# A two-block network on one core: the modulation's matrix-vector steps run beside the gate and up products, VectorE splits the down projection's weights, and loads are issued in another order

## The chip, the cores and the metric

The kernel is one program on one core of a Trainium2 chip. The metric is device time in microseconds (us) of one execution. In what follows PE is TensorE, DVE is VectorE, ACT is ScalarE, POOL is GpSimd and SP is SyncE, which in this kernel issues every DMA.

## The reference, cut to what matters

Two network blocks work on a stream `x` of 1024 positions by 1024 channels. The first block ends with a feed-forward part, and the second begins with a modulation whose vectors depend on `c` alone:

```
h2 = rms_norm(x, g_ffn)                                     # first block
x = x + (silu(h2 @ w_ffn_gate) * (h2 @ w_ffn_up)) @ w_ffn_down
c_act = silu(c)                                             # second block, c is [1, 1024]
shift, scale, gate = split(c_act @ ada_w[l] + ada_b[l], 3)  # l = 0, 1
shift, scale = split(c_act @ kv_ada_w + kv_ada_b, 2)        # for the shared keys and values
```

The hidden width is 2816, that is 22 tiles of 128. The three modulation matrices together are 1024 by 8192: eight column groups of 1024, each with eight row tiles of 128.

## The kernel before, in words

Every product runs in three passes. A float32 operand is split into a high part (`wh`, `gp`, `B2h`, a rounded copy made by ACT) and a low part (`wl`, `gq`, `B2l`, what the rounding left, made by DVE or POOL), and PE adds high times high, high times low and low times high.

**Gate and up stage** (`pe_ffn`, `dve_ffn`, `act_ffn`, `sp_ffn`). The loop runs over the 22 hidden tiles `f`. For each, a 2 by 2 block scheme with seven block products is used (`pe_pair`: P1, Q5, Q6, Q7, P2, P3, Q4 in that order, 12 matmuls each). DVE makes sums of weight blocks (`ws`) and the low parts (`wl`), and between them combines the products: U and V (`dve_uv`, after Q6 and Q5), c22 (after Q7), c12 (after P3), c21 (after Q4), and then the hidden tile (`dve_hidden`). PE adds P3 onto V and Q4 onto c22, so it waits for these two. SP stores each hidden tile to HBM (`hd`) and, behind that store in its queue, loads the gate and the up weights of the next tile but one in the four `raw` buffers.

In the order of DVE, `dve_w(key, 8)` at the head of the body of tile `f` makes the last three low parts of tile `f` and the first of tile `f + 1`. That one needs the gate weights of tile `f + 1`, which SP issued behind the store of hidden tile `f - 1`. `dve_w(key, 11)` then makes four sums and three low parts.

**Down stage** (`pe_down`). The hidden tiles come back from HBM (`gf<-hd`) in groups of 2, 4, 4, 4, 4 and 4. ACT and DVE split them (`act_down`, `dve_down`), and for each group `g` of the first five PE makes eight output tiles `j`, which DVE adds to `X[j]`. The last group belongs to the stage after it (`pe_join`), which is not changed. Weights of the down projection are loaded ahead by SP, their high part is made by ACT and their low part by POOL (`pool_ffn`).

**The modulation's steps** are 64: step `c` loads one 128 by 1024 tile of a modulation matrix (`sp_ada`, two buffers, a load waits for the step two before it), and DVE multiplies it with one column of `c_act` and adds it to an accumulator (`dve_ada`, the first of eight is a TENSOR_SCALAR). After each eight, PE sums the accumulator over the partitions with eight small matmuls (`pe_ada`) and DVE adds the bias. Before the change two steps follow each output tile of the down stage in SP's, DVE's and (each fourth tile) PE's order. The buffers are `tmp` tiles that the gate and up stage uses for the hidden tiles.

Nearly all instructions carry the line of a wrapper (L67 matmul, L73 activation, L76 tensor_tensor, L79 scalar_tensor_tensor, L82 tensor_scalar, L109 DMA), so that they are told apart by their tiles.

Of the kernel before, what the change touches and what calls it, by code (L numbers as in the profile page):

```python
# [14 lines left out]
NT = 8  # L15
# [129 lines left out]
class Net:  # L145
# [36 lines left out]
    def setup(self):  # L182
# [73 lines left out]
        self.ada = self.tmp[0:2]  # L256
        self.ada_acc = self.tmp[2:4]
# [1531 lines left out]
    def pe_down(self, e, name, g, W, rows, tiles, places, after=lambda t: None):  # L1789
        nk = len(tiles)  # L1790
        n = 1024 // nk
        acts = self.made(*zip(*places), [[("ghi", name, f), ("glo", name, f)] for f in tiles])
        for j in range(NT):
            if 128 * j % n == 0:
                u = self.unit((name, g, "w", j), self.w8(W, 128 * j, n, k0=rows, nk=nk))
            self.gemm(e, (name, g, j), u, acts, col0=128 * j % n, end=(128 * j + 128) % n == 0)
            after(8 * g + j)

    def pe_ffn(self, e):
# [11 lines left out]
        for f in range(2, self.NF):  # L1811
            self.pe_pair(e, ("ff", f), ws[0][f], ws[1][f], B)
        self.by = "pool"
        t = 0
        for g in range(5):
            if g == 2:
                self.drop(None, [MAIN + i for i in range(4)])
            self.pe_down(e, "down", g, A["w_ffn_down"][0], 128 * self.group(g)[0], self.group(g),
                         [self.GP[f] for f in self.group(g)], lambda t: self.pe_ada(e, t))
        self.drop("x", [])  # L1820

    def pe_ada(self, e, t):

        if t % 4 or not 4 <= t <= 32:
            return
        g = t // 4 - 1
# [10 lines left out]
    def sp_ffn(self, e):  # L1837
        self.sp_w(e, (("ff", 0), "begin"), 4)
        for f in range(self.NF):
            self.sp_w(e, ("ff", f), {0: 6, 21: 5}.get(f, 4))  # L1840
# [3 lines left out]
            if f >= 20:  # L1844
                self.sp_down(e, f - 20)
        self.sp_w(e, ("down", 0, "w", 0), 4)
        for j in range(NT):
            e.wait_ge(*self.at("prod", ("ff", 21), "P1" if j < 4 else "P2"))
            e.dma_start(self.X[j][:, :], self.xd[j * 128:j * 128 + 128, :]).then_inc(
                self.sig[f"xl{j}"].up(("x2", j)), 16)  # L1850
        for f in range(2, 6):
            self.sp_down(e, f)
        for g in range(5):
            for j in range(NT):
                if j in self.down_units(g)[1]:
                    self.sp_w(e, ("down", g, "w", j), 4)
                self.sp_ada(e, 8 * g + j)
            for f in self.group(g + 2) if g + 2 < 6 else ():
                self.sp_down(e, f)

    def sp_down(self, e, f):
        for event in self.down_free(f):
# [3 lines left out]
            self.sig[f"ld{f % 5}"].up(("hload", f)), 16)  # L1866

    def down_free(self, f):

        g = next(g for g in range(6) if f in self.group(g))  # L1870
        if g == 0:
            return self.set_done(self.B2)
        if g in (1, 2):
            return [("prod", ("ff", 21), "Q4")]
# [4 lines left out]
    def act_ffn(self, e):  # L1879
# [20 lines left out]
        for f in range(2, self.NF):  # L1900
# [5 lines left out]
            if f == 21:  # L1906
                self.act_down(e, 0)
            self.act_silu2(e, f)
        self.act_down(e, 1)
        self.act_w(e, ("down", 0, "w", 0))  # L1910
        for f in range(2, 6):
            self.act_down(e, f)
        for g in range(5):
            for j in self.down_units(g)[1]:
                self.act_w(e, ("down", g, "w", j))
            for f in self.group(g + 2) if g + 2 < 6 else ():
                self.act_down(e, f)
# [20 lines left out]
    def dve_ffn(self, e):  # L1938
# [21 lines left out]
        for f in range(2, self.NF):  # L1960
            key, (s, o) = ("ff", f), self.hidden_place(f)
            self.dve_w(e, key, 8)
            self.dve_uv(e, key, o)
            self.dve_c22(e, key, o)
            self.dve_w(e, key, 11)
            self.dve_c12(e, key, o, s[:, 512:1024])
            self.dve_c21(e, key, o)
            self.dve_hidden(e, f)
        for f in range(6):
            self.dve_down(e, f)  # L1970
        for g in range(5):
            for j in range(NT):
# [4 lines left out]
                self.dve_ada(e, 8 * g + j)  # L1977
            for f in self.group(g + 2) if g + 2 < 6 else ():
                self.dve_down(e, f)
# [23 lines left out]
    def pool_ffn(self, e):  # L2003
        self.pool_w(e, (("ff", 0), "begin"), 4)
        self.pool_w(e, ("ff", 0), 2)
        for g in range(5):
            for j in self.down_units(g)[1]:
                self.pool_w(e, ("down", g, "w", j))

    def sp_ada(self, e, t):
        for c in (2 * t, 2 * t + 1):
            if c >= 64:
                return
            A, g, k = self.A, c // 8, c % 8
            w, col = ((A["ada_w_2"][0], g), (A["ada_w_2"][1], g - 3), (A["kv_ada_w_2"], g - 6))[min(g // 3, 2)]
            e.wait_ge(*(self.at("adasum", c - 2) if c >= 2 else self.at("hid", 20)))
            e.dma_start(self.ada[c % 2][:, :], w[k * 128:k * 128 + 128, 1024 * col:1024 * col + 1024]).then_inc(  # L2020
                self.sig[f"ada{c % 2}"].up(("adaw", c)), 16)

    def dve_ada(self, e, t):
        vec = self.sig["vec"]
        if t % 4 == 2 and 6 <= t <= 34:
            g = t // 4 - 1
            b = (V_ADAB if g < 6 else V_KVB - 48) + 8 * g
            e.wait_ge(*self.at("prod", ("ada", g)))
            e.tensor_tensor(self.mod[:, 8 * g:8 * g + 8], self.ps(("ada", g))[:, 0:8], self.vec[:, b:b + 8],
                            ALU.add).then_inc(vec.up(("ada",), ("free", ("ada", g))), 1)  # L2030
        for c in (2 * t, 2 * t + 1):
            if c >= 64:
                return
# [4 lines left out]
            if c % 8 == 0:  # L2038
                e.wait_ge(*(self.at("prod", ("ada", c // 8 - 2)) if c >= 16 else self.at("hstored", 21)))
                e.tensor_scalar(acc[:, :], w[:, :], row, None, ALU.mult).then_inc(vec.up(("adasum", c)), 1)  # L2040
            else:
                e.wait_ge(*self.at("adasum", c - 1))
                e.scalar_tensor_tensor(out=acc[:, :], in0=w[:, :], scalar=row, in1=acc[:, :], op0=ALU.mult,
                                       op1=ALU.add).then_inc(vec.up(("adasum", c)), 1)

# [895 lines left out]
```

## Time and profile before

| what | value |
|---|---|
| median of 3 runs | 2813.74 us (2805.81 to 2814.65) |
| the profiled execution | 2809.06 us, its span 2807.2 us |
| PE busy in the span | 2614.6 us |
| gate and up stage, tiles 2 to 21, on PE | 944.5 to 1325.4 us |
| down stage (five groups) | 1325.4 to 1603.1 us |

Times are counted from the start of the span. A timeline row gives the start, the duration, the engine and the instruction with what it writes and reads, and in square brackets how long the engine had been idle and what ended that. A row of windows gives for each engine its busy time and the number of its instructions, then the granted clock of TensorE (1.00 is 2.4 GHz, 0.50 is 1.2 GHz), the share of the DMA engines that were busy and GB/s.

### The profile page before, as it was taken

What the parts mean: (1) busy time and instruction counts of PE and PEld (TensorE: products, weight loads), DVE (VectorE), ACT (ScalarE), POOL (GpSimd) and SP (SyncE); (2) the same over time, 40 slices, a digit from 0 to 9 for tenths busy, and PEclk for the clock granted to TensorE, in tenths of its full rate; (3) what the DMA queues carried; (4) which work ended last, traced back from release to release, by engine and by line L of the source; (5) the groups of instructions that cost most, each with busy time, mean ns of one, the idle gap of its engine ahead of it and who ended that gap; (6) DMA issues with size and microseconds to landing.
All of it is one profiled execution on the core that took longest, in us unless ns stands there. A gap on an engine that the chain in (4) does not pass through costs nothing. (4 is left out here: it accounts for less than half of the span.)

```text
span 2807.2 us, 31313 instructions
## 1 busy us (share of the span) xinstructions
PE 2614.6 (93%) x12184; PEld 2161.3 (77%) x12184; DVE 1551.1 (55%) x2668; ACT 945.9 (34%) x1653; POOL 802.8 (29%) x555
## 2 busy tenths in 40 slices
PE   5999999899998899999698978999999988999888
PEld 3888888678786788887577867888888866788877
DVE  5599999597426765665665474121313255007943
ACT  4432222577123323322111243222121245227742
POOL 2147422100442000000122244333342444323333
PEclk8999999999999999999798989999999998999999
DMA  4112333001353232233777321111111123332142
GB/s 158 42 38 61 90 94 108 14 1 61 129 180 104 68 90 85 73 90 106 269 229 227 114 60 38 53 38 53 45 53 45 53 62 112 120 98 72 50 143 98
DMA packets 247102, 254.33 MB, mean 91 GB/s; under 512 B 9544, under 2 KB 212780, under 8 KB 246956
## 3 DMA queue, kind: packets, MB, share of 16 engines
q1 hardware_dynamic: 246956, 252.34, 28.6%
q8 instruction: 98, 1.61, 0.2%
q14 instruction: 48, 0.39, 0.0%
HBM read 204.03 MB, written 47.22 MB: 90 GB/s over the span
## 5 line engine op out<-in xcount | busy, mean ns | idle before, releaser
L76 POOL TENSOR_TENSOR wl<-raw,wh 128x512 fp32r<-128x512 f32 (+1 forms) x354 | 467.2, 1340 | 1172.6 <-ACT wh L73 1172.4
L73 ACT ACTIVATE wh<-raw 128x512 fp32r<-128x512 f32 (+1 forms) x409 | 238.9, 621 | 382.7 <-PE ps L67 241.3
L73 ACT ACTIVATE tmp<-ps 128x1024 f32<-128x1024 f32 (+5 forms) x164 | 132.8, 812 | 526.8 <-PE ps L67 520.3
L67 PE MATMUL ps<-bh,wh 128*128 128x512 f32 x800 | 263.8, 401 | 24.6 <-POOL bl L76 9.3
L67 PE MATMUL ps<-bl,wh 128*128 128x512 f32 x800 | 259.6, 396 | 0.0
L67 PE MATMUL ps<-bh,wl 128*128 128x512 f32 x800 | 259.2, 395 | 0.0
L67 PE MATMUL ps<-B2h,wh 128*128 128x512 f32 x616 | 243.2, 395 | 14.9 <-DVE B2l L76 4.9
L67 PE MATMUL ps<-B2l,wh 128*128 128x512 f32 x616 | 241.7, 392 | 0.0
L67 PE MATMUL ps<-B2h,wl 128*128 128x512 f32 x616 | 241.6, 392 | 0.0
L67 PE MATMUL ps<-ah,wh 128*128 128x512 f32 (+1 forms) x608 | 191.6, 392 | 14.1 <-DVE xt L85 10.2
L67 PEld LDWEIGHTS ps<-bh,wh 128*128 128x128 f32 x800 | 153.3, 192 | 66.0 <-issue 21.7
L67 PE MATMUL ps<-al,wh 128*128 128x512 f32 (+1 forms) x608 | 190.4, 390 | 0.0
L67 PE MATMUL ps<-ah,wl 128*128 128x512 f32 (+1 forms) x608 | 190.4, 390 | 0.0
L67 PEld LDWEIGHTS ps<-bh,wl 128*128 128x128 f32 x800 | 153.5, 192 | 32.6
L67 PEld LDWEIGHTS ps<-bl,wh 128*128 128x128 f32 x800 | 153.7, 192 | 31.8 <-issue 0.5
L100 DVE MATCH_REPLACE8 sm<-m,sm 128x384 f32<-128x384 f32 (+2 forms) x192 | 166.5, 873 | 0.0
L97 DVE MAX8 m<-sm 128x8 f32<-128x384 f32 (+2 forms) x192 | 160.7, 877 | 0.0
L76 POOL TENSOR_TENSOR gl<-tmp,gh 128x1024 fp32r<-128x1024 f32 x32 | 76.7, 2397 | 273.2 <-ACT gh L73 273.2
L67 PE MATMUL ps<-gh,wh 128*128 128x512 f32 x448 | 150.0, 393 | 4.0 <-POOL gl L76 4.0
L73 ACT ACTIVATE tmp<-tmp,st 128x128 f32<-128x128 f32 (+7 forms) x224 | 135.6, 606 | 50.7 <-DVE st L82 48.8
L67 PEld LDWEIGHTS ps<-B2h,wh 128*128 128x128 f32 x616 | 116.9, 190 | 43.5 <-issue 11.8
L67 PE MATMUL ps<-gl,wh 128*128 128x512 f32 x448 | 149.1, 391 | 0.0
(227 smaller groups left out, 5245.0 us busy)
## 6 DMA issues: line engine op xcount, KB each, us to landing
tmp<-in_ada_w SPq DMA_DIRECT2D x48, 512.0 KB, 4.1
raw<-in_w_in SPq DMA_DIRECT2D x37, 512.0 KB, 4.5
raw<-in_a_w_in SPq DMA_DIRECT2D x32, 512.0 KB, 3.9
raw<-in_w_ffn_gate SPq DMA_DIRECT2D x24, 512.0 KB, 4.5
hd<-tmp SPq DMA_DIRECT2D x22, 512.0 KB, 3.3
gf<-hd SPq DMA_DIRECT2D x22, 512.0 KB, 7.5
raw<-in_w_ffn_down SPq DMA_DIRECT2D x21, 512.0 KB, 5.2
raw<-in_a_w_out SPq DMA_DIRECT2D x20, 512.0 KB, 3.4
```

Of the source, the lines that this page charges most:

```text
L67: return self.e.matmul(*a, **k) if self.e else Ins()
L73: return self.e.activation(*a, **k) if self.e else Ins()
L76: return self.e.tensor_tensor(*a, **k) if self.e else Ins()
L97: return self.e.max(*a, **k) if self.e else Ins()
L100: return self.e.match_replace(*a, **k) if self.e else Ins()
```

## The change

The 64 modulation steps leave the down stage. They now run in the bodies of the hidden tiles 2 to 17, four each, at four places of DVE's order: behind `dve_w(key, 8)`, behind `dve_uv`, behind `dve_w(key, 11)` and behind `dve_c21`. Their loads stand in SP's order between the weight loads of a tile and the store of its hidden tile. PE's eight sums stand behind P1 of the tiles 4, 6, ... 18. Buffers and accumulators are tiles 4 to 7 of the main area in place of `tmp`.

In the down stage DVE instead of POOL makes the low parts of the weights. The splits of the hidden tiles of a group stand between the additions of the group before (`down_step`), those of the first six tiles in and behind the bodies of the hidden tiles 20 and 21. SP loads the hidden tiles 0 and 1 once the last modulation sum is through PE, tiles 2 to 9 and `X` as soon as single products of the last hidden tile have read the memory that they take, and the later groups at fixed places between the weight loads.

```diff
         self.GF = [m(f"gf{i}", i) for i in low]
-        self.ada = self.tmp[0:2]
-        self.ada_acc = self.tmp[2:4]
+        self.ada = [m(f"ada{i}", 4 + i) for i in range(2)]
+        self.ada_acc = [m(f"adacc{i}", 6 + i) for i in range(2)]
...
         self.by = "dve"
         for f in range(2, self.NF):
-            self.pe_pair(e, ("ff", f), ws[0][f], ws[1][f], B)
-        self.by = "pool"
-        t = 0
+            self.pe_pair(e, ("ff", f), ws[0][f], ws[1][f], B, {"P1": lambda: self.pe_ada(e, f)})
         for g in range(5):
             if g == 2:
                 self.drop(None, [MAIN + i for i in range(4)])
             self.pe_down(e, "down", g, A["w_ffn_down"][0], 128 * self.group(g)[0], self.group(g),
-                         [self.GP[f] for f in self.group(g)], lambda t: self.pe_ada(e, t))
+                         [self.GP[f] for f in self.group(g)])
+        self.by = "pool"
...
-        if t % 4 or not 4 <= t <= 32:
+    def pe_ada(self, e, f):
+
+        if f % 2 or not 4 <= f <= 18:
             return
-        g = t // 4 - 1
+        g = f // 2 - 2
...
     def sp_ffn(self, e):
         self.sp_w(e, (("ff", 0), "begin"), 4)
         for f in range(self.NF):
-            self.sp_w(e, ("ff", f), {0: 6, 21: 5}.get(f, 4))
+            self.sp_w(e, ("ff", f), {0: 6, 21: 6}.get(f, 4))
+            if f == 1:
+                self.sp_ada(e, 0)
+                self.sp_ada(e, 1)
+            for c in self.ada_steps(f):
+                self.sp_ada(e, c + 2)
+            if f == 20:
+                for i in self.group(0):
+                    self.sp_down(e, i)
+            if f == 21:
+                for j in range(4):
+                    self.sp_x(e, j, "P1")
+                for i in self.group(1):
+                    self.sp_down(e, i)
+                for j in range(4, NT):
+                    self.sp_x(e, j, "P2")
+                self.sp_w(e, ("down", 0, "w", 0), 4)
             e.wait_ge(*self.at("hid", f))
             e.dma_start(self.hd[f * 128:f * 128 + 128, :], self.hidden_place(f)[1][:, :]).then_inc(
                 self.sig[f"st{f % 2}"].up(("hstored", f)), 16)
-            if f >= 20:
-                self.sp_down(e, f - 20)
-        self.sp_w(e, ("down", 0, "w", 0), 4)
-        for j in range(NT):
-            e.wait_ge(*self.at("prod", ("ff", 21), "P1" if j < 4 else "P2"))
-            e.dma_start(self.X[j][:, :], self.xd[j * 128:j * 128 + 128, :]).then_inc(
-                self.sig[f"xl{j}"].up(("x2", j)), 16)
-        for f in range(2, 6):
-            self.sp_down(e, f)
         for g in range(5):
-            for j in range(NT):
-                if j in self.down_units(g)[1]:
-                    self.sp_w(e, ("down", g, "w", j), 4)
-                self.sp_ada(e, 8 * g + j)
-            for f in self.group(g + 2) if g + 2 < 6 else ():
-                self.sp_down(e, f)
+            for j in self.down_units(g)[1]:
+                self.sp_w(e, ("down", g, "w", j), 4)
+                loads = {(0, 4): self.group(2), (2, 0): self.group(3), (3, 0): self.group(4), (3, 4): self.group(5)}
+                for f in loads.get((g, j), ()):
+                    self.sp_down(e, f)
+
+    def sp_x(self, e, j, read):
+
+        e.wait_ge(*self.at("prod", ("ff", 21), read))
+        e.dma_start(self.X[j][:, :], self.xd[j * 128:j * 128 + 128, :]).then_inc(
+            self.sig[f"xl{j}"].up(("x2", j)), 16)
...
-            self.sig[f"ld{f % 5}"].up(("hload", f)), 16)
+            self.sig[f"ld{f % 8}"].up(("hload", f)), 16)
...
         if g == 0:
-            return self.set_done(self.B2)
+            return [("prod", ("ada", 7))]
         if g in (1, 2):
-            return [("prod", ("ff", 21), "Q4")]
+            return [("prod", ("ff", 21), ("Q6", "P3")[g - 1])]
...
             if f == 21:
-                self.act_down(e, 0)
+                for i in (2, 3):
+                    self.act_down(e, i)
             self.act_silu2(e, f)
-        self.act_down(e, 1)
-        self.act_w(e, ("down", 0, "w", 0))
-        for f in range(2, 6):
-            self.act_down(e, f)
+            if f == 20:
+                for i in (0, 1):
+                    self.act_down(e, i)
+        for i in (4, 5):
+            self.act_down(e, i)
+        self.act_w(e, ("down", 0, "w", 0), 8)
         for g in range(5):
-            for j in self.down_units(g)[1]:
-                self.act_w(e, ("down", g, "w", j))
-            for f in self.group(g + 2) if g + 2 < 6 else ():
-                self.act_down(e, f)
+            for j in range(NT):
+                if j in self.down_units(g)[1]:
+                    self.act_w(e, ("down", g, "w", j))
+                for i in self.down_step(g, j):
+                    self.act_down(e, i)
+
+    def down_step(self, g, j):
+
+        return self.group(g + 1)[j - 2:j - 1] if 1 <= g and 2 <= j <= 5 else ()
...
         for f in range(2, self.NF):
             key, (s, o) = ("ff", f), self.hidden_place(f)
             self.dve_w(e, key, 8)
+            steps = self.ada_steps(f)
+            self.dve_ada(e, steps[:1])
             self.dve_uv(e, key, o)
+            self.dve_ada(e, steps[1:2])
             self.dve_c22(e, key, o)
             self.dve_w(e, key, 11)
+            self.dve_ada(e, steps[2:3])
             self.dve_c12(e, key, o, s[:, 512:1024])
+            self.dve_mod(e, f)
+            if f == 21:
+                for i in (2, 3):
+                    self.dve_down(e, i)
             self.dve_c21(e, key, o)
+            self.dve_ada(e, steps[3:4])
             self.dve_hidden(e, f)
-        for f in range(6):
-            self.dve_down(e, f)
+            if f == 20:
+                for i in (0, 1):
+                    self.dve_down(e, i)
+        for i in (4, 5):
+            self.dve_down(e, i)
         for g in range(5):
             for j in range(NT):
                 e.wait_ge(*self.at("prod", ("down", g, j)))
                 e.wait_ge(*(self.at("fx", g - 1, j) if g else self.at("x2", j)))
                 e.tensor_tensor(self.X[j][:, :], self.X[j][:, :], self.ps(("down", g, j)), ALU.add).then_inc(
                     vec.up(("fx", g, j), ("free", ("down", g, j))), 1)
-                self.dve_ada(e, 8 * g + j)
-            for f in self.group(g + 2) if g + 2 < 6 else ():
-                self.dve_down(e, f)
+                if j in self.down_units(g)[1]:
+                    self.dve_w(e, ("down", g, "w", j))
+                for i in self.down_step(g, j):
+                    self.dve_down(e, i)
...
     def pool_ffn(self, e):
         self.pool_w(e, (("ff", 0), "begin"), 4)
         self.pool_w(e, ("ff", 0), 2)
-        for g in range(5):
-            for j in self.down_units(g)[1]:
-                self.pool_w(e, ("down", g, "w", j))
...
+    def ada_steps(self, f):
+        return range(4 * f - 8, 4 * f - 4) if 2 <= f <= 17 else range(0)
+
+    def sp_ada(self, e, c):
+        if c >= 64:
+            return
+        A, g, k = self.A, c // 8, c % 8
+        w, col = ((A["ada_w_2"][0], g), (A["ada_w_2"][1], g - 3), (A["kv_ada_w_2"], g - 6))[min(g // 3, 2)]
+        for event in [("adasum", c - 2)] if c >= 2 else self.set_done(self.B2):
+            e.wait_ge(*self.at(*event))
+        e.dma_start(self.ada[c % 2][:, :], w[k * 128:k * 128 + 128, 1024 * col:1024 * col + 1024]).then_inc(
+            self.sig[f"ada{c % 2}"].up(("adaw", c)), 16)
...
+    def dve_mod(self, e, f):
+        if f % 2 or not 4 <= f <= 18:
+            return
+        g = f // 2 - 2
+        b = (V_ADAB if g < 6 else V_KVB - 48) + 8 * g
+        e.wait_ge(*self.at("prod", ("ada", g)))
+        e.tensor_tensor(self.mod[:, 8 * g:8 * g + 8], self.ps(("ada", g))[:, 0:8], self.vec[:, b:b + 8],
+                        ALU.add).then_inc(self.sig["vec"].up(("ada",), ("free", ("ada", g))), 1)
...
-         + [f"{n}{i}" for n in ("st", "ld") for i in range(5)] + [f"os{i}" for i in range(4)])
+         + [f"st{i}" for i in range(5)] + [f"ld{i}" for i in range(8)] + [f"os{i}" for i in range(4)])
```

## Rows read from the trace of the kernel before

**Rows 1.** The page: span of the execution.
```profile
span 2807.2 us, 31313 instructions
```

**Rows 2.** Windows: gate and up, the down stage, its beginning and its end.
```profile
1040.00:1100.00 60.00, 60.00 (x266) 49.70 (x265) 37.14 (x55) 17.74 (x31) 0.00 (x0) 1.00 0.28 81
1325.40:1352.90 27.50, 15.24 (x48) 11.49 (x48) 10.29 (x10) 6.85 (x8) 3.62 (x3) 0.72 0.83 324
...
1325.40:1603.10 277.70, 235.16 (x993) 192.75 (x994) 161.26 (x135) 42.92 (x57) 55.74 (x36) 0.88 0.65 216
1580.00:1602.70 22.70, 22.70 (x102) 18.77 (x100) 4.88 (x4) 2.53 (x4) 5.81 (x5) 1.00 0.14 47
```

**Rows 3.** Waits of the down stage: engine and tile, released by; total us, times, longest.
```profile
PE ps L67 <- DVE tmp L79: 30.3, 7, 13.9
...
DVE tmp L79 <- DMA tmp<-in_ada_w: 25.8, 24, 2.0
...
DVE tmp L79 <- DMA tmp<-in_kv_ada_w: 13.7, 10, 3.0
```

**Rows 4.** Timeline of DVE at the end of the down stage: additions to X.
```profile
1581.37 1.22 DVE L76 TENSOR_TENSOR X<-X,ps 128x1024 f32<-128x1024 f32 x1 [4.14 <-PE ps L67]
...
1603.12 1.22 DVE L76 TENSOR_TENSOR X<-X,ps 128x1024 f32<-128x1024 f32 x1 [4.22 <-PE ps L67]
```

**Rows 5.** Timeline of DVE over one hidden tile of the gate and up stage.
```profile
1096.87 0.69 DVE L76 TENSOR_TENSOR tmp<-tmp,ps 128x512 f32<-128x512 f32 x1 [2.03 <-PE ps L67]
1097.69 1.22 DVE L79 SCALAR_TENSOR_TENSOR tmp<-tmp,tmp 128x1024 f32<-128x1024 f32 x1
...
1104.49 0.69 DVE L76 TENSOR_TENSOR wl<-raw,wh 128x512 fp32r<-128x512 f32 x1 [3.06 <-ACT wh L73]
1105.10 1.41 DVE L76 TENSOR_TENSOR tmp<-tmp,ps 128x512 f32<-128x512 f32 x2
1107.82 0.69 DVE L76 TENSOR_TENSOR tmp<-tmp,ps 128x512 f32<-128x512 f32 x1 [1.31 <-PE ps L67]
...
1111.56 1.28 DVE L76 TENSOR_TENSOR wl<-ws,wh 128x512 fp32r<-128x512 f32 x2
1113.19 0.69 DVE L76 TENSOR_TENSOR tmp<-tmp,ps 128x512 f32<-128x512 f32 x1 [0.35 <-PE ps L67]
1115.91 0.69 DVE L76 TENSOR_TENSOR tmp<-tmp,ps 128x512 f32<-128x512 f32 x1 [2.03 <-PE ps L67]
```

**Rows 6.** Timeline of SP in the same tile: store of a hidden tile, then a gate load.
```profile
1098.94 0.34 SPq L109 DMA_DIRECT2D hd<-tmp  x1
1099.33 0.43 SPq L109 DMA_DIRECT2D raw<-in_w_ffn_gate  x1
```

**Rows 7.** Timeline of ACT: high part of a gate tile just loaded, this tile and another.
```profile
1103.83 0.63 ACT L73 ACTIVATE wh<-raw 128x512 fp32r<-128x512 f32 x1 [3.12 <-DMA raw<-in_w_ffn_gate]
...
1123.67 0.63 ACT L73 ACTIVATE wh<-raw 128x512 fp32r<-128x512 f32 x1 [3.92 <-DMA raw<-in_w_ffn_gate]
```

**Rows 8.** Timeline of DVE in the down stage: modulation steps and their neighbours.
```profile
1354.76 1.28 DVE L79 SCALAR_TENSOR_TENSOR tmp<-tmp,cact,tmp 128x1024 f32<-128x1024 f32 x1
1355.96 1.21 DVE L76 TENSOR_TENSOR X<-X,ps 128x1024 f32<-128x1024 f32 x1
...
1402.44 0.75 DVE L82 TENSOR_SCALAR tmp<-tmp,cact 128x1024 f32<-128x1024 f32 x1
```

**Rows 9.** Timeline of PE: one modulation sum (eight matmuls, two records each).
```profile
1423.28 1.95 PE L67 MATMUL ps<-ones,tmp 128*128 128x1 f32 x16 [1.21 <-DVE tmp L79]
```

**Rows 10.** DMA issues: KB of each, median us from issue to landing.
```profile
tmp<-in_ada_w SPq DMA_DIRECT2D x48, 512.0 KB, 4.1
...
raw<-in_w_ffn_gate SPq DMA_DIRECT2D x24, 512.0 KB, 4.5
```

**Rows 11.** Timeline of ACT: hidden tiles 2 to 5, split as they land.
```profile
1345.63 1.06 ACT L73 ACTIVATE gp<-gf 128x1024 fp32r<-128x1024 f32 x1 [10.97 <-DMA gf<-hd]
...
1349.41 1.06 ACT L73 ACTIVATE gp<-gf 128x1024 fp32r<-128x1024 f32 x1 [0.17 <-DMA gf<-hd]
```

More of the change, by code:

```diff
@@ L1787, in down_units, with pe_down @@
         return n, [j for j in range(NT) if 128 * j % n == 0]
-    def pe_down(self, e, name, g, W, rows, tiles, places, after=lambda t: None):
+    def pe_down(self, e, name, g, W, rows, tiles, places):
         nk = len(tiles)
@@ L1796, in pe_down @@
             self.gemm(e, (name, g, j), u, acts, col0=128 * j % n, end=(128 * j + 128) % n == 0)
-            after(8 * g + j)
     def pe_ffn(self, e):
@@ L1818, in pe_ffn @@
             self.pe_down(e, "down", g, A["w_ffn_down"][0], 128 * self.group(g)[0], self.group(g),
-                         [self.GP[f] for f in self.group(g)], lambda t: self.pe_ada(e, t))
+                         [self.GP[f] for f in self.group(g)])
+        self.by = "pool"
         self.drop("x", [])
-    def pe_ada(self, e, t):
-        if t % 4 or not 4 <= t <= 32:
+    def pe_ada(self, e, f):
+        if f % 2 or not 4 <= f <= 18:
             return
-        g = t // 4 - 1
+        g = f // 2 - 2
         p, acc = self.take(e, ("ada", g), False), self.ada_acc[g % 2]
@@ L2005, in pool_ffn, with dve_ada @@
         self.pool_w(e, ("ff", 0), 2)
-        for g in range(5):
-            for j in self.down_units(g)[1]:
-                self.pool_w(e, ("down", g, "w", j))
[L2013 to L2023, printed above, removed]
-        vec = self.sig["vec"]
[L2025 to L2033, printed above, removed]
+    def ada_steps(self, f):
[9 more added lines that the diff above has]
+            self.sig[f"ada{c % 2}"].up(("adaw", c)), 16)
+    def dve_ada(self, e, steps):
+        vec = self.sig["vec"]
+        for c in steps:
             acc = self.ada_acc[c // 8 % 2]
@@ L2038, in dve_ada @@
             if c % 8 == 0:
-                e.wait_ge(*(self.at("prod", ("ada", c // 8 - 2)) if c >= 16 else self.at("hstored", 21)))
+                if c >= 16:
+                    e.wait_ge(*self.at("prod", ("ada", c // 8 - 2)))
                 e.tensor_scalar(acc[:, :], w[:, :], row, None, ALU.mult).then_inc(vec.up(("adasum", c)), 1)
```

## The prediction

> **What bounds the kernel now.** I read the page for the span [rows 1], then windows over the stages that the change touches, then the waits, and last the timelines of single engines. In the windows the gate and up stage is a wall: 60 us of PE in 60 us, at the full clock (1.00, that is 2.4 GHz), with DVE busy for 37.1 us of them and POOL for none [rows 2]. There PE sets the pace: the same combination follows itself after 1115.91 - 1096.87 = 19.04 us [rows 5], that is seven block products of 2.72 us (1115.91 - 1113.19). The down stage is different. It lasts 277.7 us and PE is busy for 235.2, at a mean clock of 0.88 [rows 2], so that 42.5 us are idle and many busy ones slow. The waits say why: PE stood 30.3 us for the accumulator of the modulation, in seven waits of which the longest took 13.9, and DVE in its turn stood 39.5 us for loads of modulation tiles [rows 3]. The rest lies at the beginning: from 1325.4 to 1352.9 PE does 15.2 us of work at a clock of 0.72 [rows 2], because hidden tiles 2 to 5 land only from 1345.6 to 1349.4 and their splits stand ahead of the first addition in DVE's order [rows 11].
>
> **What the down stage costs when nothing stands in its way.** It has 8 output tiles x (2 + 4 x 4) hidden tiles x 6 matmuls = 864 matmuls. At the stage's end, with the sums gone and the clock at 1.00, an output tile of 24 matmuls takes (1603.12 - 1581.37) / 4 = 5.44 us [rows 4]; 864 are 36 such, 195.8 us. Now it takes 277.7, so 81.9 us can go. Of these, eight sums of 1.95 us [rows 9], 15.6 us, are moved and not removed.
>
> **What can remain of it.** Stalls of the new order at the seam. The queues speak for a seamless one: tiles 0 and 1 can be loaded 19 us before they are needed. Tiles 2 to 5 are needed only after the 96 matmuls of group 0, 21.8 us into the stage. Behind the last raw loads come X 0 to 3 and tiles 2 to 5; eight transfers at the spacing in which four landed, (1349.41 - 1345.63) / 3 = 1.26 us [rows 11], are 10 us. If these can be issued at Q6 of tile 21, some 11 us before its end, they have landed about when the stage begins. DVE then holds c21 of the last tile behind the splits of tiles 2 and 3. PE needs the bank of c21 only at its fourth output tile (8.2 us in), and the bank of the first addition at its fifth (10.9 us in). In the groups of four, DVE has 8 additions, 8 low parts and 4 splits, 8 x 1.22 for the additions [rows 4], 8 x 0.61 for the low parts [rows 5] and 4 x 1.22 for splits of the additions' size, 19.5 us, under 43.5 us of PE, and with POOL's low parts gone from this stage, nothing waits for POOL. I take 2 us of stalls, with bounds of 0 and 12 (half of the 27.5 - 15.2 us idle at the beginning now, and the slow clock behind it).
>
> **What the moved steps cost in the gate and up stage.** On PE: the eight sums, 15.6 us, with nothing to hide them, since PE is full there. That is the lower bound. On DVE: four steps per tile. A step's duration is 1.28 us and the next instruction starts 1.20 us after it (1355.96 - 1354.76); the first of eight is a TENSOR_SCALAR of 0.75 us [rows 8], which saves 0.5 in every second tile. DVE has the time: 37.1 / 60 x 19.04 = 11.8 us busy per tile, plus 4 x 1.20 is 16.6. But it isn't free to use it, because the order closes a loop over the load of the gate weights: hidden tile stored, gate load issued behind it, landed, high part by ACT, low part by DVE, and then in DVE's order everything up to the next hidden tile. I add it up around one tile [rows 5 to 7]:
>
> from the low part of the fresh tile (1104.49) to U, 0.61; U and V, 1.34; c22, four sums and three low parts, 1107.82 to 1112.8, 4.95; c12, 0.61; c21, 0.61; the hidden tile, 1.23: together 9.35 us without waits. Four steps of 1.20 stand between these: 14.15 us (13.7 where one is the short one, with 0.07 for the bias; mean 13.9). From the end of the hidden tile to the store, 0.03; to the issue of the gate load, 0.39; to the high part, 1103.83 - 1099.33 = 4.50, in one tile 5.30 (1123.67, behind an issue 19.04 later), mean taken as 4.65; to the low part, 0.66. That is 5.7 us, and the loop is 19.65 us.
>
> PE's own mean with a sum in every second tile is 19.04 + 0.98 = 20.0 us. The loops are about equal. What decides is what the modulation's own transfers do to the gate load: the load that follows the fourth step is issued 1.2 us before the store, in the same queue, so that the gate load has one more transfer of 512 KB close ahead of it. At the spacing of 1.26 us [rows 11] it can cost from 0 to 1.26 us per tile. I take 0.5, since a modulation load lands 4.1 us after its issue [rows 10] and has a head start of 1.6 (1.2, 0.03 and 0.39). The loop is then 20.15 us, and 16 tiles grow by 16 x (20.15 - 19.04) = 17.8 us. PE's sums lie inside that, because the larger of two loops decides. Before they meet there is a slack: V is done at 1106.51 and P3, which adds onto it, starts at 1113.19 - 2.72 = 1110.47, 4.0 us later [rows 5]. Two steps move V, the fourth of the tile before (through the later store and load) and the first of this tile, 2.4 us together, and leave 1.6. At the head, the two first modulation loads stand before the store of hidden tile 1 and delay the gate load of tile 3 by up to 2 x 1.26 = 2.5 us, of which 1 us reaches PE. Growth of the stage: 19 us, with bounds of 15.6 (PE alone) and 16 x (20.9 - 19.04) + 3 = 33.
>
> The loads of the steps themselves are covered. A load is issued when the step two before it is done. Between a first and a third step of a tile lie 1.20 + 1.34 + 1.20 + 4.95 = 8.7 us, between a second and a fourth about the same, and a landing takes 4.1 [rows 10].
>
> The rows show that transfers issued together land 1.26 us apart [rows 11], and that one issued with a store just ahead of it takes 4.50 us [rows 6, 7]; they don't show one with a modulation load and a store ahead. The Trainium skill (DMA: Bandwidth & Descriptors, section "Two DMAs through the same engine are not ordered") states that within one queue of one DMA engine descriptors start in order. By this rule, which speaks against the change, the gate load begins only behind what is left of the modulation load, and the sum is that of the second rival below; if loads only overlapped, it would be that of the first. No run here shows which yet.
>
> **The sum.** -81.9 + 2 + 19 = -61 us on an execution of 2809.06 us: 2748 us. That execution lies 4.7 us under the median of the runs, so that the same difference from the median gives 2753. I forecast 2750 us.
>
> **The rivals.**
> PE alone sets the pace: the gate load isn't disturbed, the loop stays at 19.65 under PE's 20.0. For it: both numbers are so close. The stage grows by 15.6 and the sum is -66, 2743 us. Chance 0.2.
> The modulation load delays the gate load by its whole 1.26 us: loop 20.9, growth 33 at most, sum -81.9 + 2 + 33 = -47, 2762 us. For it: the loads go through one queue, and landed one behind the other where many stood in it [rows 11]. Chance 0.2.
> The seam stays a stall: tiles 2 to 5 come late all the same, since X and the weights crowd the same 20 us, and c21 and the first addition stand behind them on DVE. 12 us in place of 2: -51, 2758 us. Against it: group 0 gives 21.8 us of cover. Chance 0.1.
> The steps wait for their loads in their new place as in their old: DVE stood 39.5 us for 64 of them [rows 3], 0.6 us each, at most 3.0. In the gate and up stage every such wait lies in the loop, since DVE works in order. At 0.6 us the loop is 20.15 + 2.4 = 22.6 us, growth 58, sum -22, 2787 us. It turns to slower than before at 16 x (T - 19.04) + 1 > 79.9, T = 24.0, that is a wait of about 1 us per step; at the longest of 3.0 us T is 32.2 and the kernel takes 16 x 13.2 + 1 - 79.9 = 132 us more, 2941 us. Against it: the 8.7 us of lead. Chance 0.07, of which 0.04 with waits of over 1 us and slower.
> The forecast as it stands: 0.43.
>
> **How the numbers follow.** The three nearest cases lie from 2743 to 2762 us and with the spread of the runs (2805.8 to 2814.7) that is 2738 to 2772. The range reaches to the seam and the disturbed load together, and leaves out the waits per step: 2738 to 2774. Faster by over 0.3% (8 us, about what a measurement of this kernel can tell from no change) holds in all cases but the last: 0.94; same 0.02, slower 0.04.
>
> **What the profile of the changed kernel would show.** The down stage near 196 us with PE at a clock of 1.00 and no wait for an accumulator; POOL without low parts there. In the gate and up stage the period of two tiles near 40.3 us with steps, 38.1 in tiles 18 to 21; if PE waits there, it waits before P3 for V or before a sum for the fourth step, and ACT shows how long after its issue the gate load landed (4.5, 5.0 or 5.8 us). The prediction is wrong if DVE shows idle time ended by modulation loads in that stage, if the short waits of PE there take the granted clock down as those of the down stage went with 0.88, or if the first additions of the down stage come more than 12 us after its begin.

## The result and the profile after

The changed kernel takes 2777.55 us (median of 4 runs, 2773.63 to 2782.27), and the kernel before took 2809.77 us beside it on the same chip (4 runs, 2804.96 to 2814.65). The ratio is 0.9886, with a 95% interval from 0.9859 to 0.9913: faster by 32 us. The forecast was 2750 us with a range of 2738 to 2774. The direction was right; the gain is about half of the one forecast, and the time lies 3.6 us above the range.

The page of the changed kernel gives the span, and the DMA issues with their KB and the median us from issue to landing:

```profile
span 2774.3 us, 31328 instructions
...
ada<-in_ada_w SPq DMA_DIRECT2D x48, 512.0 KB, 3.5
...
raw<-in_w_ffn_gate SPq DMA_DIRECT2D x24, 512.0 KB, 6.0
```

The span shrank by 32.9 us [rows 1]. The gate load took 4.5 us before [rows 10] and takes 6.0 now. The windows over the two stages say where the time went:

```profile
944.50:1373.20 428.70, 413.24 (x1805) 338.46 (x1804) 298.29 (x414) 116.05 (x204) 0.00 (x0) 0.96 0.55 166
1373.20:1569.10 195.90, 195.90 (x866) 162.19 (x865) 91.25 (x93) 41.54 (x57) 6.32 (x5) 1.00 0.31 112
```

The second row is the down stage: 195.9 us in place of 277.7 [rows 2], with PE busy all the time, at the full clock. DVE's last additions there follow each other after 1569.27 - 1563.83 = 5.44 us, the same as in rows 4, and DVE waits for PE:

```profile
1563.83 1.22 DVE L76 TENSOR_TENSOR X<-X,ps 128x1024 f32<-128x1024 f32 x1 [3.08 <-PE ps L67]
1569.27 1.22 DVE L76 TENSOR_TENSOR X<-X,ps 128x1024 f32<-128x1024 f32 x1 [4.22 <-PE ps L67]
```

So the down stage is 81.8 us shorter. The first row is the gate and up stage, which took 1325.4 - 944.5 = 380.9 us before and takes 428.7 now: +47.8 us, where 19 were forecast. In it PE is idle for 428.7 - 413.24 = 15.5 us, and the mean granted clock is 0.96. The waits of that stage (us in total, times, longest):

```profile
ACT wh L73 <- DMA raw<-in_w_ffn_gate: 119.6, 19, 8.4
...
PE ps L67 <- DVE adacc L79: 9.7, 8, 1.3
...
PE ps L67 <- DVE tmp L76: 5.7, 5, 2.9
```

PE waits ahead of each of its eight sums, 1.2 us each, and 5.7 us more ahead of P3, for V. No row of this stage shows DVE waiting for a modulation tile.

The loop that sets the pace can be followed in three timelines. SP, with the last of four modulation loads issued 1.2 us before the store:

```profile
1142.96 0.33 SPq L109 DMA_DIRECT2D hd<-tmp  x1
1143.33 0.43 SPq L109 DMA_DIRECT2D raw<-in_w_ffn_gate  x1
...
1164.62 0.33 SPq L109 DMA_DIRECT2D hd<-tmp  x1
1164.99 0.43 SPq L109 DMA_DIRECT2D raw<-in_w_ffn_gate  x1
```

ACT, with the high part of that gate tile:

```profile
1149.87 0.63 ACT L73 ACTIVATE wh<-raw 128x512 fp32r<-128x512 f32 x1 [6.52 <-DMA raw<-in_w_ffn_gate]
```

DVE, from its low part to the hidden tile:

```profile
1150.53 0.69 DVE L76 TENSOR_TENSOR wl<-raw,wh 128x512 fp32r<-128x512 f32 x1 [5.79 <-ACT wh L73]
1151.14 1.28 DVE L79 SCALAR_TENSOR_TENSOR adacc<-ada,cact,adacc 128x1024 f32<-128x1024 f32 x1
...
1163.38 1.22 DVE L79 SCALAR_TENSOR_TENSOR tmp<-tmp,tmp 128x1024 f32<-128x1024 f32 x1
```

From issue to high part are 1149.87 - 1143.33 = 6.54 us, to the low part 0.66, along DVE to the end of the hidden tile (1163.38 + 1.22 = 1164.60) 14.07, to the next gate issue 0.39: 21.66 us. The forecast put 5.15 + 0.66 + 13.9 + 0.03 + 0.39 here; only the first term is far off. From the store of hidden tile 1 (947.22) to that of tile 17 (1295.75) a tile takes 21.8 us, where 20.15 were forecast.

PE meets this loop at its sums:

```profile
1163.51 1.95 PE L67 MATMUL ps<-ones,adacc 128*128 128x1 f32 x16 [1.23 <-DVE adacc L79]
...
1166.71 0.63 PE L67 MATMUL ps<-B2l,wh 128*128 128x512 f32 x1
1167.13 0.63 PE L67 MATMUL ps<-B2h,wl 128*128 128x512 f32 x1
```

The sum waits 1.23 us for the fourth step. A short time behind it, matmuls start 0.42 us apart in place of 0.227, that is at half the clock. Windows of this place, the wait's end with the sum, the four us behind it, and four us later (the column before the DMA share is the clock):

```profile
1163.40:1165.50 2.10, 1.99 (x17) 1.99 (x18) 2.10 (x4) 0.45 (x1) 0.00 (x0) 1.00 0.77 201
1165.50:1169.50 4.00, 4.00 (x11) 3.14 (x11) 0.90 (x2) 0.00 (x0) 0.00 (x0) 0.57 0.98 339
1172.00:1176.00 4.00, 4.00 (x19) 3.30 (x19) 3.73 (x5) 0.00 (x0) 0.00 (x0) 1.00 0.42 131
```

A clock of 0.57 over 4 us is a loss of 1.7 us. Behind six of the eight sums the windows show such a stretch, behind the last two about twice as long:

```profile
1252.00:1258.00 6.00, 6.00 (x16) 4.84 (x17) 0.94 (x2) 0.12 (x1) 0.00 (x0) 0.50 0.97 314
```

Behind the sums at 991.52 and 1121.06, which waited as long (1.26 and 1.24 us), the clock stays at 1.00.

The chain of waits over two tiles puts these together. The cycle is mixed: it runs through the gate load and DVE up to the fourth step, and from there through PE's sum and the six products behind it.

```profile
1143.33 6.51 DMA raw<-in_w_ffn_gate
1149.87 0.64 ACT wh L73
...
1162.26 1.21 DVE adacc L79
1163.47 0.04 issue
1163.51 20.04 PE ps L67 x88
...
1185.38 1.22 DVE tmp L79
1186.60 0.40 DVE wl L76
1187.00 6.54 DMA raw<-in_w_ffn_gate
```

From gate issue to gate issue 1187.00 - 1143.33 = 43.7 us for two tiles, where 2 x 19.04 = 38.1 were before and 40.3 forecast. SP's stores give the whole: from the store of hidden tile 1 to that of tile 17 are 348.5 us, where they were 1251.27 - 946.41 = 304.9. That is +43.7, of which 4.6 lie in the first of these 16 tiles, the one at the head (below). Another 0.8 us lie ahead of them and 3.3 behind them, where PE works through the slow clock behind the last sum; together these are the 47.8 of the windows.

### The profile page after: what moved, and what is told of

Its sections match the earlier page's. It is cut to its first block, busy times and chain, and to the rows that moved or that the text cites. A ratio compares the mean times of both kernels' runs of the same rounds, so it can differ in the third digit from the quotient of the medians.

```text
span 2774.3 us, 31328 instructions
## 1 busy us (share of the span) xinstructions
PE 2610.9 (94%) x12184; PEld 2155.5 (78%) x12184; DVE 1550.4 (56%) x2704; ACT 943.1 (34%) x1653; POOL 747.8 (27%) x519
## 4 chain that ended last, share of the span: by engine, by line
PE 69%; DVE 17%; ACT 6%; DMA 3%; issue 3%; POOL 1%; SPq 0%; DVEq 0%; POOLq 0%; ACTq 0%
PE ps L67 68%; ACT tmp L73 3%; DVE tmp L103 2%; DVE tmp L79 2%; DMA raw<-in_w_ffn_gate 2%; DVE tmp L76 2%; DVE adacc L79 1%; DVE wl L76 1%; DVE ws L76 1%; DVE ptl L79 1%; DVE p2l L76 1%; DVE st L82 1%; ACT bh L73 1%; PE ps L70 1%; DVE tmp L82 1%
## 5 line engine op out<-in xcount | busy, mean ns | idle before, releaser
L76 POOL TENSOR_TENSOR wl<-raw,wh 128x512 fp32r<-128x512 f32 (+1 forms) x328 | 426.2, 1321 | 1197.7 <-DVE gl L76 665.3
L67 PE MATMUL ps<-B2h,wh 128*128 128x512 f32 x616 | 250.2, 406 | 19.5 <-DVE tmp L76 9.9
```

What stands on the lines that cost most here:

```text
L67: return self.e.matmul(*a, **k) if self.e else Ins()
L76: return self.e.tensor_tensor(*a, **k) if self.e else Ins()
```

## The experiments

Each edit is made in the changed kernel unless it says otherwise. Medians are of 4 runs unless another number is given, ratios are to the kernel before on the same chip. The windows of the stage start at 944.50 us in every run, and PE is a few matmuls further or less far there: the changed kernel counts 1805 in the stage, e1 1813 and e4 1821. A matmul takes 0.227 us, so a difference between two stages is good to 2 to 4 us.

### e1_weights_first: every weight load one tile earlier

```diff
-            self.sp_w(e, ("ff", f), {0: 6, 21: 6}.get(f, 4))
+            self.sp_w(e, ("ff", f), 6)
```

> One edit on the changed kernel: in the gate and up stage SP issues the gate and up loads of tile f + 2 at the head of its order for tile f, as soon as the buffers are free, and no longer behind the store of hidden tile f. The stage (tiles 2 to 21 on PE) took 380.8 us before the change and 428.7 after it. Theory L (the loop over the gate load: hidden tile stored, gate load issued behind it, landed in 6.3 us, low part, DVE's order up to the next hidden tile, sets the period): with the load issued some 15 us earlier DVE no longer waits for it and PE alone sets the pace, 380.8 + 15.6 us of sums = 396 us, up to 410 where the clock still falls behind each sum; the time falls by 19 to 32 us to about 2747 to 2759 us. Rival S (PE's sums are the price: each with the wait ahead of it and the slow clock behind it costs 5 to 6 us whatever DVE does): the stage stays above 420 us and the time within 8 us of the changed kernel.

Measured: 2744.83 us (2743.49 to 2745.64), ratio 0.9778 (0.9759 to 0.9797). Windows over the two stages:

```profile
944.50:1340.90 396.40, 396.40 (x1813) 330.30 (x1812) 300.75 (x415) 116.21 (x204) 0.00 (x0) 1.00 0.56 181
1340.90:1536.80 195.90, 195.90 (x866) 162.20 (x865) 91.22 (x93) 41.08 (x57) 6.31 (x5) 1.00 0.30 110
```

SP issues a gate load at the same place of the cycle as before, behind a store and when a low part has freed its buffer, but what it loads is needed one tile later. DVE waits for PE again:

```profile
1113.48 1.41 DVE L76 TENSOR_TENSOR tmp<-tmp,ps 128x512 f32<-128x512 f32 x2 [3.99 <-PE ps L67]
```

The gate load still takes 5.8 us (the page's median), and it costs nothing. So the loop over the gate load was what set the pace, and PE's sums with their waits were not a price of their own: opening it takes the stage to 396.4 us, PE's own time with the sums, and takes 33 us off the kernel. All 64 steps and all of their loads are still in this stage.

### e2_sums_behind_q5: PE's sums one product later

```diff
-            self.pe_pair(e, ("ff", f), ws[0][f], ws[1][f], B, {"P1": lambda: self.pe_ada(e, f)})
+            self.pe_pair(e, ("ff", f), ws[0][f], ws[1][f], B, {"Q5": lambda: self.pe_ada(e, f)})
```

> One edit on the changed kernel: PE's eight modulation sums stand behind Q5 of their tile and not behind P1, 2.7 us later, so that the fourth step of the tile before is done when PE comes to the sum. Theory L: the waits ahead of the sums (1.2 us each) go, but DVE's loop over the gate load still sets the period, so the time falls by at most 8 us. Rival S: the wait ahead of the sum is what lets the clock fall to half behind it (about 3.4 us at half clock cost 1.7 us, eight times), so that wait and slow clock go together: the time falls by 8 x (1.2 + 1.7) = 23 us, and the granted clock of the stage is 1.00.

Measured: 2772.88 us (2762.45 to 2773.96), ratio 0.987 (0.9844 to 0.9896); the interval includes the ratio of the changed kernel. The waits ahead of the sums are gone, and longer ones for V stand in their place. The wait view of the stage:

```profile
PE ps L67 <- DVE tmp L76: 15.4, 6, 3.3
```

PE is idle as long as before this edit, and the clock still falls behind the longer waits (PE busy 408.6 us, 12.2 over the 396.4 of e1). Behind five of the six waits, those of 2.2 to 3.3 us, it falls with no sum near; behind the sixth, of 1.76 us, it doesn't, nor behind the four waits for V of 0.35 to 1.06 us in the changed kernel. A sum's place moves the wait but doesn't shorten the loop.

### e3_no_modulation_loads: no transfers of the steps but the first two

```diff
     def sp_ada(self, e, c):
-        if c >= 64:
+        if c >= 2:
             return
...
-            e.wait_ge(*self.at("adaw", c))
+            e.wait_ge(*self.at("adaw", c % 2))
```

> The changed kernel with the loads of the modulation steps 2 to 63 left out: all 64 steps work on the first two tiles, so the modulation's values are not those of the reference; DVE's and PE's work is the same. Theory T (it is the modulation's own transfers that stretch the gate load from 4.65 to 6.3 us after its issue): the gate load lands in 4.5 to 4.7 us again, the loop falls from 21.8 to about 20.2 us per tile and the stage by 16 x 1.6 = 26 us, to about 403 us, time about 2752 us. Rival (the gate load is stretched by the store and the up load, or by the time of its issue in SP's order): it still takes about 6.3 us and the time stays within 8 us of the changed kernel.

Measured: 2752.03 us (2751.31 to 2761.16), ratio 0.9812 (0.9787 to 0.9836). The gate load's median is back at 4.5 us, and the stage takes 407.3 us:

```profile
944.50:1351.80 407.30, 402.78 (x1813) 333.16 (x1813) 299.00 (x415) 117.11 (x204) 0.00 (x0) 0.99 0.31 96
```

So the transfers of the steps cost 428.7 - 407.3 = 21 us of the stage. 11 us above the 396.4 of e1 are left. 3.0 of them are PE's wait at the head, where the first two modulation loads still stand ahead of a gate load, and the clock is low behind it; 1.5 are three short waits ahead of sums, which remain with the steps' instructions in DVE's order.

### e4_fourth_load_behind_weights: which transfer it is

```diff
             for c in self.ada_steps(f):
-                self.sp_ada(e, c + 2)
+                if c > 0:
+                    self.sp_ada(e, c + 1)
```

Each modulation load stands one place later in SP's order. The one that stood 1.2 us ahead of the store now stands behind the weight loads of the next tile. The number of loads is the same.

> One edit on the changed kernel: of the four modulation loads of a tile, the one that waits for the fourth step stands behind the store of the hidden tile and behind the gate and up loads in SP's order, and no longer just ahead of them. Theory T (the one modulation load that is in flight when the gate load is issued stretches it): the gate load lands in about 4.65 us after its issue, as before the change, and the stage falls by 16 x 1.2 to 1.7 = 19 to 27 us, time 2750 to 2759 us. Rival (all modulation loads together, or something else, stretch it): still about 6.3 us, time within 8 us.

Measured: 2758.27 us (2754.61 to 2760.37), ratio 0.9823 (0.9799 to 0.9848). The timelines of SP and of ACT give issue and high part:

```profile
1158.45 0.43 SPq L109 DMA_DIRECT2D raw<-in_w_ffn_gate  x1
```

```profile
1162.91 0.63 ACT L73 ACTIVATE wh<-raw 128x512 fp32r<-128x512 f32 x1 [4.60 <-DMA raw<-in_w_ffn_gate]
```

That is 4.46 us, and the page's median is 4.5: as with no modulation loads at all. The delay of the gate load comes from that one transfer standing ahead of it. The stage:

```profile
944.50:1356.90 412.40, 407.80 (x1821) 336.72 (x1821) 300.70 (x418) 118.17 (x207) 0.00 (x0) 0.98 0.54 173
```

4.6 us of idle PE are left, 2.9 of them at the head and 1.6 in three short waits ahead of sums, and 407.80 - 396.40 = 11.4 us of longer busy time. Of that 1.8 are the eight matmuls more in the window, most of the rest is slow clock (0.98 of the stage). So with the gate load as fast as before the change, the stage is still 412.4 - 380.9 = 31.5 us longer than it was, where 19 were forecast.

### e10_fourth_load_and_q5: no wait ahead of a sum

The edits of e2 and e4 together.

> The kernel with the fourth modulation load behind the weights, with in addition PE's sums behind Q5 and not behind P1. In the former the stage took 412.4 us: 396.4 us of work at full clock, 4.6 us idle and 11.4 us in matmuls slowed by the lower clock, which it showed behind five sums or waits. Theory C (the clock falls to half where a sum follows a wait, be it of a quarter of a microsecond, and a sum alone or a wait alone does not do it): with the step before the sum long done, only the first tile's wait of 3 us stays, the stage falls to about 401 us and the time by about 11 us to 2747 us. Rival (a sum alone lets the clock fall): the stage stays at 410 us or more. The run with the weights first showed eight sums without a wait and a clock of 1.00, which speaks for C, but all its waits were gone at once.

Measured: 2748.56 us (2746.58 to 2750.13), ratio 0.9781 (0.9765 to 0.9798). The stage, and in PE's timeline its only wait in it:

```profile
944.50:1344.90 400.40, 397.45 (x1810) 330.62 (x1809) 299.09 (x415) 117.00 (x204) 0.00 (x0) 1.00 0.57 178
```

```profile
961.15 0.50 PE L67 MATMUL ps<-B2h,wh 128*128 128x512 f32 x1 [2.95 <-DVE tmp L76]
```

PE's busy time is 1 us over that of e1. Eight sums of 128x1 matmuls run here and in e1 without a fall of the clock; with a wait ahead of them (six of eight in the changed kernel) it falls. The sums alone don't do it.

### e9_before_weights_first: the same order of loads without the steps

In the kernel before:

```diff
-            self.sp_w(e, ("ff", f), {0: 6, 21: 5}.get(f, 4))
+            self.sp_w(e, ("ff", f), {20: 5, 21: 5}.get(f, 6))
```

> The kernel before with the gate and up loads issued at the head of a tile's order and not behind the store of the hidden tile, as in the first experiment. Theory L: before the change PE sets the pace and DVE had over 7 us of waits per tile, so the load's place costs nothing: within 6 us of before, the gate and up stage at 380.8 us. Rival: PE gains in that stage too (stage under 378 us).

Measured: 2809.13 us (10 runs, 2803.47 to 2812.09), ratio 0.9995 (0.9986 to 1.0005): no difference. Over the stretch of the stage in the kernel before, PE is never idle and makes the same 1681 matmuls:

```profile
944.50:1325.40 380.90, 380.90 (x1681) 315.34 (x1681) 229.36 (x340) 116.44 (x206) 4.89 (x4) 1.00 0.29 87
```

Where PE sets the pace the loop over the gate load has slack, and opening it gives nothing; the 33 us of e1 are what the loop had cost once the steps stood in it.

### e6_pool_splits: POOL makes the down stage's low parts again

```diff
+        self.by = "pool"
         for g in range(5):
...
         self.pool_w(e, ("ff", 0), 2)
+        for g in range(5):
+            for j in self.down_units(g)[1]:
+                self.pool_w(e, ("down", g, "w", j))
```

> Undoes one part on the changed kernel: POOL and not DVE makes the low parts of the down weights. The down stage took 195.9 us after the change, PE without a gap. Theory (the splitting engine was cover in the down stage once the modulation had left it; a POOL low part takes 1.3 us where DVE takes 0.61, eight per 43.5 us): the down stage stays within 2 us of 195.9 and the time within 8 us of the changed kernel. Rival (POOL's low parts, lengthened where DVE reads two tiles at once, come late for PE): the down stage takes 5 us or more longer.

Measured: 2775.97 us (2772.53 to 2777.33), ratio 0.9879 (0.9862 to 0.9895), and a stretch over the down stage in which PE is never idle and POOL has 51 us of work:

```profile
1370.00:1570.00 200.00, 200.00 (x884) 165.50 (x883) 79.16 (x62) 42.76 (x59) 50.98 (x38) 1.00 0.32 119
```

Moving the splits to DVE is worth nothing here: once the steps are gone, neither engine is near PE.

### e7_old_seam and e8_only_the_move

e7 gives the hidden tiles 0 to 5, `X` and the first weights of the down stage their old places in SP's, ACT's and DVE's order:

```diff
-            if f == 20:
-                for i in self.group(0):
-                    self.sp_down(e, i)
-            if f == 21:
-                for j in range(4):
-                    self.sp_x(e, j, "P1")
-                for i in self.group(1):
-                    self.sp_down(e, i)
-                for j in range(4, NT):
-                    self.sp_x(e, j, "P2")
-                self.sp_w(e, ("down", 0, "w", 0), 4)
...
+            if f >= 20:
+                self.sp_down(e, f - 20)
+        self.sp_w(e, ("down", 0, "w", 0), 4)
+        for j in range(NT):
+            self.sp_x(e, j, "P1" if j < 4 else "P2")
+        for f in range(2, 6):
+            self.sp_down(e, f)
```

e8 has the edits of e6 and of e7, so that of the change only the move of the steps is left.

> Undoes one part on the changed kernel: the loads of the first six hidden tiles and of X, and their splits on ACT and DVE, stand again in the order of before (tile 0 behind the store of tile 20, tile 1 behind that of 21, then X, then tiles 2 to 5). Theory (the old seam lost what PE did not do between 1325.4 and 1352.9: 15.2 us busy at clock 0.72 is 11 us of work in 27.5): the down stage takes 14 to 20 us longer than 195.9 and the time rises by as much, to about 2792 to 2798 us. Rival (the stall there came from the modulation's loads in the same queues): under 5 us.

> Undoes both, so that only the move of the modulation steps is left of the change (with the later groups' loads and splits at their new places). Theory: additive with the two before, 14 to 20 us slower than the changed kernel, so that the move brings 12 to 18 of the 32 us and the seam the rest. Rival (with both undone POOL's late low parts meet the late tiles): over 25 us slower, about the time of before.

Measured: e7 2792.75 us (2792.68 to 2800.51), ratio 0.9948 (0.9932 to 0.9965); e8 2795.64 us (2794.41 to 2800.22), ratio 0.9955 (0.994 to 0.9969). The stages of e7 in the windows, and in PE's timeline the first product of its down stage:

```profile
944.50:1378.30 433.80, 416.05 (x1811) 341.02 (x1810) 299.69 (x416) 115.31 (x203) 0.00 (x0) 0.96 0.52 156
1378.30:1588.60 210.30, 201.85 (x865) 165.86 (x866) 90.83 (x92) 42.60 (x57) 6.31 (x5) 0.96 0.34 122
```

```profile
1378.31 0.70 PE L67 MATMUL ps<-gp,wh 128*128 128x512 f32 x2 [3.37 <-DVE gq L76]
```

The down stage is 14.4 us longer than with the new order, by idle time and by a clock of 0.96, and the border comes later by a wait of 3.4 us and what else the last tiles lose. By the ratios the new seam is worth (0.9948 - 0.9886) x 2810 = 17 us. e8 and e7 are alike within their intervals, which agrees with e6. So of the 32 us gained, the move of the steps itself brings (1 - 0.9955) x 2810 = 13 us (9 to 17 by its interval), and the seam the rest.

## Why the prediction was right in part and wrong in part

**The down stage: right.** Forecast -81.9 + 2 us, measured -81.8; the count of 36 output tiles at 5.44 us gives the stage to 0.1 us, and the stalls were 0 of the 2 allowed. That the new order closes the seam is shown by e7. The cover named for it held: the rival in which the seam stays a stall is out.

**PE's sums: right.** 15.6 us forecast; e1, in which PE is never idle and never slow, is longer by 396.40 - 380.81 = 15.6. The kernel before, over the stage:

```profile
944.50:1325.40 380.90, 380.81 (x1681) 314.98 (x1679) 228.12 (x338) 117.45 (x203) 6.33 (x5) 1.00 0.29 87
```

That it agrees to a tenth is luck: the window of e1 holds 132 matmuls more, of which 128 are the sums, and a sum without a wait takes 1.84 us there and not 1.95.

**DVE's path along the loop: right.** 13.9 us forecast as the mean, 14.07 in the rows above, 1142.93 - 1129.33 = 13.6 in the tile ahead of it, which has the short step.

**Waits for the modulation loads: rightly held unlikely.** There is none in the stage, and the side on which the kernel gets slower falls with it.

**The gate load: the step that failed.** The prediction put it so: "At the spacing of 1.26 us [rows 11] it can cost from 0 to 1.26 us per tile. I take 0.5". Over 15 tiles with steps, from 971.42 to 1275.11, issue to high part takes 6.33 us on the mean (5.6 to 7.3) against the 4.65 of before: 1.7 us more, beyond the upper bound itself. The bound was drawn from landings of transfers that had queued up together [rows 11]. e4 shows that the single transfer issued 1.6 us ahead is the whole of it, by putting it elsewhere: 4.46. With the measured 1.7 in place of 0.5 the loop is 19.65 + 1.7 = 21.35 us. The Trainium skill (DMA: Bandwidth & Descriptors, section "Two DMAs through the same engine are not ordered") has descriptors start in order within a queue; the direction agrees with it. The size measured here, 6.54 - 4.65 = 1.9 us in the tile shown, is above the 1.26 us that the prediction worked out with that rule beside it.

**The clock: named, not priced.** The prediction listed a falling clock as something that would prove it wrong and gave it no term. PE's busy time in the changed kernel is 413.24 - 396.40 = 16.8 us above e1's, for eight matmuls fewer. That is as much as the idle time itself (15.5 us), and more than the 14.8 us by which the stage lies beyond the bound of 33.

**"The larger of two loops decides": too simple.** The loop over the load is the longer in an odd tile, PE with its sum in an even one, and the sum waits for the step in the odd tile, so that the two lengths stand in a row. With the forecast's landing and the full clock the mixed cycle would be 5.15 + 0.66 + 12.98 (low part to the start of the sum behind the fourth step) + 18.28 (sum and six products) + 3.45 (c21, fourth step, hidden tile, issue) = 40.5 us for two tiles; that alone is 0.2 us more than forecast. With a landing of 6.54 and PE's part at 20.04 it is the 43.7 measured. By terms, for this pair: landing +1.4, clock +1.8, order +0.2; eight like it would be 27 us. e4 says the same by experiment: a gate load of 4.5 us takes the stage from 428.7 to 412.4, half of the way to the 396.4 of e1. The other half stays, in the wait at the head, in short waits ahead of sums and in the clock behind both, so the mis-sized load alone doesn't explain the miss.

**The head.** One us was taken for the two first modulation loads ahead of the gate load of tile 3. Its timeline on SP, and PE's wait that follows:

```profile
945.98 1.19 SPq L109 DMA_DIRECT2D ada<-in_ada_w  x2
947.22 0.49 SPq L109 DMA_DIRECT2D hd<-tmp  x1
947.75 0.44 SPq L109 DMA_DIRECT2D raw<-in_w_ffn_gate  x1
```

```profile
960.22 0.50 PE L67 MATMUL ps<-B2h,wh 128*128 128x512 f32 x1 [2.91 <-DVE tmp L76]
```

That gate tile's high part starts at 956.83, 9.08 us behind its issue; in the kernel before it was 4.58 us. The delay is 4.5 us, where up to 2.5 were allowed, and 2.9 us of it reach PE.

**The stage.** It missed the forecast by 47.8 - 19 = 28.8 us. 43.7 - 17.8 = 25.9 of them lie in the 16 tiles with steps, the one at the head among them, and the other 2.9 ahead of and behind these.

**The time.** -81.8 in the down stage, +47.8 in the gate and up stage and +1.1 elsewhere are -32.9 us of the span. With the gate load out of the loop the first rival's 2743 us nearly come: e1 takes 2744.8. That rival asked only for an undisturbed gate load, and this isn't enough: e4 has it and takes 2758.3. (Its sum of -66 also leaves out the 2 us of stalls that the other sums have.)

**Open.** Why one transfer ahead delays the next by more than the 1.26 us between the landings of a crowd isn't settled; no run varied its size or its distance. e3 and e4 keep some slow clock with waits of under 1 us, two sums of the changed kernel with waits of 1.24 and 1.26 us bring none, and what makes the difference was not tried.

## What to carry to other kernels

Where a step moves out of a stalled stage into one that looks full on one engine, write down the loop that runs through the in-order queues (store, load behind it, split, combine, store) and add every instruction and every transfer of the step to it: a load of the step that stands just ahead of the loop's own load in the same queue can cost more than the spacing of landings suggests (here 1.7 us a tile for a spacing of 1.26). First look whether the loop can be opened by issuing its load for one tile later; where the buffers allowed it here, the same delay cost nothing. It is worth something only once the loop sets the pace (33 us with the steps, 0 without). And when short waits of PE appear, price the clock behind them as well as the waits: here the one cost about as much as the other.

## What the runs showed of the hardware

- A load of 512 KB in SP's queue takes 4.5 us from issue to high part with a store just ahead of it, and 6.3 us on the mean where a 512 KB load stands ahead of the store as well; at the head, with two such loads ahead, it takes 9.1 us. Landings of a crowd are 1.26 us apart [rows 11]; the delay of a lone follower is larger.
- Waits of PE of 1.2 us, each followed by 1.95 us of 128x1 matmuls, were followed by stretches at 1.2 GHz in six of eight cases (a clock of 0.57 over 4 us behind four of them, 0.50 over 6 us behind two); the same sums without the wait (e1, e10) left the clock at 2.4 GHz. Waits without a sum left it there when they took 0.35 to 1.76 us (five) and not when they took 2.2 to 3.3 us (five in e2). The Trainium skill (TensorE: Matmul & The Clock Gate, section "Why this matters for your kernels") names idle gaps between bursts as what takes the clock down; the waits of this case agree in direction. The runs show that short ones are enough where a sum stands behind them; why isn't shown.
- The steps' transfers doubled the share of busy DMA engines in the stage (from 0.28 [rows 2] to 0.55), and DVE's steps ran at their old 1.28 us.
